# Score blocks in one fill bank beside the projection, and another fill plan, in the gated DeltaNet layers

**Trace summary.** One profiled execution on the slowest core, in us unless ns is written; L12 is line 12 of the kernel. 1 busy time (PEld: TensorE's weight loads), 2 busy tenths in 40 slices (PEclk: granted clock), 3 DMA queues, 4 the chain that ended last, 5 costly groups with the idle time before them and its releaser, 6 DMA issues. The chain is left out here.

```text
span 3544.9 us, 57234 instructions
## 1 busy us (share of the span) xinstructions
PE 3242.1 (91%) x22569; PEld 2092.4 (59%) x22569; DVE 1729.0 (49%) x3559; ACT 1469.5 (41%) x3018; POOL 620.3 (17%) x520
## 2 busy tenths in 40 slices
PE   5679999999999979899789999787999999999989
PEld 2247777777777754455345555344666667666654
DVE  0145566566565641235332334345566666666631
ACT  0225545545455521155322444233555554545420
POOL 0012322322323300011000000001323223222300
PEclk9689999999999999999899998798999999999989
DMA  9620111111111021012211110201111111111130
GB/s 377 249 59 23 54 43 38 48 43 43 44 43 48 27 113 68 15 54 64 105 30 36 39 33 10 92 19 41 43 40 46 46 52 40 47 46 47 28 149 24
DMA packets 208039, 218.49 MB, mean 62 GB/s; under 512 B 18330, under 2 KB 154980, under 8 KB 207652
## 3 DMA queue, kind: packets, MB, share of 16 engines
q1 hardware_dynamic: 207780, 214.90, 18.8%
HBM read 195.21 MB, written 19.66 MB: 61 GB/s over the span
## 5 line engine op out<-in xcount | busy, mean ns | idle before, releaser
L866 PE MATMUL ps<-hT,W 128*128 128x512 f32 (+1 forms) x2688 | 1012.8, 505 | 6.4 <-ACT arena L1075 6.4
L866 PEld LDWEIGHTS ps<-hT,W 128*128 128x128 f32 x2688 | 469.7, 191 | 219.7 <-issue 170.0
L2102 PE MATMUL ps<-arena 128*128 128x512 f32 x1024 | 455.0, 603 | 53.0 <-DMA arena<-in_lru_w_out 24.6
L1265 DVE CAST_PREDICATED arena<-mask,ps 128x384 bf16<-128x384 uint32 x448 | 252.9, 565 | 294.2 <-PE ps L922 202.7
L2102 PEld LDWEIGHTS ps<-arena 128*128 128x128 f32 x1024 | 196.8, 194 | 297.4 <-issue 297.4
L1092 ACT CAST arena<-ps 128x384 bf16<-128x384 f32 x384 | 166.4, 479 | 336.3 <-PE ps L909 335.6
L1267 DVE CAST_PREDICATED arena<-mask,ps 128x384 bf16<-128x384 uint32 x448 | 250.5, 559 | 0.0
L1806 PE MATMUL ps<-hT,W 128*128 128x256 f32 (+1 forms) x640 | 227.9, 495 | 6.3 <-DMA W<-in_att_w_in 6.0
L1377 POOL TENSOR_TENSOR arena<-arena 128x768 f32<-128x768 f32 (+1 forms) x32 | 43.5, 1359 | 995.2 <-ACT arena L1128 995.2
L465 PE MATMUL ps<-hT,W 128*128 128x512 f32 (+1 forms) x576 | 194.5, 500 | 16.3 <-DVE W L1166 10.6
L1240 DVE SCALAR_TENSOR_TENSOR arena<-arena,vec 128x770 f32<-128x770 f32 (+1 forms) x192 | 189.6, 988 | 6.8
(11 more groups left out here) (270 smaller groups left out, 5767.0 us busy)
## 6 DMA issues: line engine op xcount, KB each, us to landing
arena<-in_ada_w SPq DMA_DIRECT2D x24, 2048.0 KB, 19.6
W<-in_gdn_w_in SPq DMA_DIRECT2D x96, 512.0 KB, 4.0
W<-decay_rows SPq DMA_DIRECT2D x64, 384.0 KB, 5.1
arena<-in_gdn_w_out SPq DMA_DIRECT2D x32, 512.0 KB, 12.4
arena<-gated SPq DMA_DIRECT2D x32, 384.0 KB, 10.2
gated<-arena SPq DMA_DIRECT2D x24, 384.0 KB, 2.3
W<-in_lru_w_in SPq DMA_DIRECT2D x16, 512.0 KB, 3.9
W<-in_att_w_in SPq DMA_DIRECT2D x16, 512.0 KB, 5.1
```

The source lines that it names most:

```text
L866: mm = pe.matmul(ps[:, b, 0:t1 - t0], env.W[:, slot, i, :], env.hT[:, i, t0:t1], start=(i == 0), stop=(i == KD - 1))
L1265: dve.copy_predicated(half_cols(Mb[d], s, d), wide(env.m4[:, d, lv]), src_m).then_inc(*inm.up(m, lv, d, "m"))
L2102: return pe.matmul(ps[:, bank(n) + i, :], v.g[:, k, t * P:(t + 1) * P], v.w[:, k, i * 512:(i + 1) * 512], start=(k == 0), stop=(k == KC - 1))
```

**Starting point.**

| | us |
|---|---|
| median of three runs | 3544.84 |
| the profiled execution | 3546.69 |
| its span, first to last instruction | 3544.9 |
| TensorE busy | 3242.1 (91%) |
| VectorE busy | 1729.0 (49%) |
| ScalarE busy | 1469.5 (41%) |
| GpSimd busy | 620.3 (17%) |
| mean granted TensorE clock | 0.955 of full speed |

**Task.**

```python
decay = jnp.exp(jnp.where(incl, gc[..., :, None] - gc[..., None, :], -jnp.inf))
kb = k * beta[..., None]
a_mat = jnp.where(strict, jnp.einsum("bhncd,bhnmd->bhncm", kb, k) * decay, 0.0)
t_mat = a_mat + jnp.eye(cs, dtype=f32)
rhs = jnp.concatenate([v * beta[..., None], kb * jnp.exp(gc)[..., None]], axis=-1)
sol = lax.linalg.triangular_solve(t_mat, rhs, left_side=True, lower=True, unit_diagonal=True)
u, w = sol[..., :dv], sol[..., dv:]
qk = jnp.einsum("bhncd,bhnmd->bhncm", q, k) * decay
...
def step(s, inp):
    v_new = u_i - jnp.einsum("bhcd,bhde->bhce", w_i, s)
    o_i = einsum(q_i, s) + einsum(qk_i, v_new)
    s = s * d_i[..., None, None] + jnp.einsum("bhcd,bhce->bhde", k_i, v_new)
...
o = rmsnorm(o_forward + o_backward, g_norm) * silu(z);  y = o @ w_out
```

**Modification.** The four E now share bank 6 (the slot's `bank`), each behind the ScalarE copy of the one before, and the first projection stands in pieces between them in bank 7 (`BESIDE_E`); E no longer waits for `mtf`. The first E waits for the copy of whatever used bank 6 last in the slot before. `FILL` and `AFTER` are new: fewer fill matmuls up to step 15, more at 17, and t0/t1 at step 18, between the two halves of t3. ScalarE's table change moves from the end of step 18 to the end of step 17. `score` moves on VectorE from step 1 to the end of the slot before, and the masking of `KK` from step 17 of an even slot to step 0 of the odd one.

```diff
-FILL = (10, 8, 4, 5, 5, 4, 5, 5, 3, 5, 5, 4, 5, 5, 5, 4, 7, 0)
-AFTER = {"x": 12, "G": 15, "k": 15, "t": POS - 2}
+FILL = (9, 9, 4, 5, 5, 4, 5, 5, 3, 5, 5, 4, 5, 5, 4, 3, 5, 5)
+AFTER = {"x": 12, "G": 15, "k": 15, "t": POS - 1}
...
-FRONT_OF_E = (6, 3)
+BESIDE_E = {8: (0, 2, 4, 6, 8), 16: (0, 1, 2, 3, 8)}
...
-    bank = 6
...
-        steps = []
+        steps, bank = [], 6
...
-                if use[0] != "E":
-                    last_in[b] = (n, use)
+                last_in[b] = (n, use)
...
-            front = FRONT_OF_E[int(beside[1])]
-            add(beside, bank, 0, front)
+            parts = BESIDE_E[8 if beside[1] == "0" else 16]
             for i in range(4):
-                add(f"E{i}", i)
-            add(beside, bank, front)
-            bank = 13 - bank
+                add(f"E{i}", bank)
+                add(beside, 13 - bank, parts[i], parts[i + 1])
...
-            goal += 99 if p >= POS - 2 else FILL[p] if p < 2 else FILL[p] * share
+            goal += 99 if p == POS - 1 else FILL[p] if p < 2 else FILL[p] * share
...
                     pe.wait_ge(el.sem, el.at(m, 5))
-                    pe.wait_ge(mtf.sem, mtf.at(m - 1, d))
...
-                if p == POS - 1 and m in U:
+                if p == 17 and m in U:
                     hold(env, act)
                     act.preload_act_table_set(LNEXP)
...
                     dve.tensor_tensor(halves(MT[d]), halves(MT[d]), both_banks(d), ALU.add).then_inc(*mtf.up(m, d))
-
-        def score(m):
-
-            for d in BOTH:
-                dve.wait_ge(aev.sem, aev.at(m - 1 if m % 2 == 0 else m - 2, "G1"))
-                c = LO // P
-                dve.tensor_tensor(QKD[m % 2][d][:, c:NT], QKD[m % 2][d][:, c:NT], v.QK[:, c:NT], ALU.mult).then_inc(*qkd.up(m, d))
+                for d in BOTH:
+                    dve.wait_ge(aev.sem, aev.at(m - 1 if m % 2 == 0 else m - 2, "G1"))
+                    c = LO // P
+                    dve.tensor_tensor(QKD[m % 2][d][:, c:NT], QKD[m % 2][d][:, c:NT], v.QK[:, c:NT], ALU.mult).then_inc(*qkd.up(m, d))
...
+                if p == 0 and n % 2 and m in U:
+                    dve.wait_ge(aev.sem, aev.at(n - 1, "G1"))
+                    dve.tensor_tensor(v.KK, v.KK, v.offneg.unsqueeze(1).broadcast_to([P, NT, P]), ALU.mult).then_inc(*kkn.up(m // 2))
...
-                if p == 1 and n in U:
-                    score(n)
...
-                if p == 17 and n % 2 == 0 and n + 2 in U:
-                    dve.wait_ge(aev.sem, aev.at(n, "G1"))
-                    dve.tensor_tensor(v.KK, v.KK, v.offneg.unsqueeze(1).broadcast_to([P, NT, P]), ALU.mult).then_inc(*kkn.up(n // 2 + 1))
```

**Predicted.** TensorE was taken to bound the kernel. Terms 23.4 + 20.9 + 11.9 - 15.1 + 5.4 = 46.5 us on the profiled 3546.7 gave 3593.2, so 3591 against the median; own range 3575 to 3608, wide range 3560 to 3622.

**Effect.** Run time went up by 1.8%.

The changed kernel takes 3610.5 us (median of 4 runs, 3607.8 to 3611.4), the kernel before took 3545.7 beside it; the ratio is 1.0185, 95% interval 1.0168 to 1.0203. It is slower by 65 us where 46.5 us were forecast: the right sign, and 18 us short. The time lies inside the wide range, 3560 to 3622, and just above the forecast's own, 3575 to 3608.

What follows compares the result with a forecast made beforehand.

Steps and rivals of the forecast that it cites:

- (1): Slot end: TensorE idles before t1 and the first E, 23.4 us in layer 0 and 20.9 in layer 3.
- (2): Between the four E: each comes 1.40 us after the last, ScalarE's exp covered by 0.17, so no cost.
- (3): Step 15: less fill while t1 waits for VectorE, so TensorE idles; 11.9 us in the sum.
- (4): Step 12: Z1 and x1 no longer wait for ScalarE's copy of x0; -7.7 us and -7.4 us.
- (5): The four odd slots, n = -1 and 14 of both layers, whose end is a chain: together 5.4 us.
- Rival A: Layer 3's waits behind the first E shrink by at most 19.2 us: 3572, or half, 3582; chance 0.14.
- B: At the slot's end ScalarE is never late, so TensorE doesn't stop at E: 3542 us; chance 0.08.
- C, the clock: A wait at each slot's start lowers TensorE's clock: 46 us more, 3637; chance 0.07.
- D, the table change at double: In its new place ScalarE's table change costs one more 1.28 us load: 36 us more, 3627; chance 0.05.

Runs made afterwards that it cites:

- the run with pieces between: Kernel before, each E still in its own bank, with the projection's front matmuls between the four E instead of ahead of them: ratio 1.0026.
- the fill plan alone: Kernel before with only the change's fill plan from step 2 on and t0/t1 at step 18, E and table change as before: ratio 1.0029.

**Why the prediction was right, and where it missed.**

(1) *The first E.* Right in mechanism and size. Forecast for an even slot of layer 0: 0.21 before t1 and 1.46 before E. The trace has 905.73 to 906.63 for t0 and t1, 0.90 where 0.66 are work, and 906.96 to 908.42: 0.24 and 1.46. Its counterproof is the run with the table at the end. Behind the odd slots of layer 3 E waits less, 0.91 of idle or 1.08 from start to start for a forecast of 1.06, since only t0 has its bank.

(2) *E one behind the other: "cover 0.17: nothing."* This is the step that failed. The exp were never late, as I said. But I counted the time from E to E as a sum of the two kinds in rows of their own, 0.53 + 0.86 = 1.40, and it is 908.42 to 909.92, 1.50, and 1.49 for the next two (909.92, 911.41, 912.90). Term 2 should have read 28 x 3 x 0.10 = 8.4 us, and the run with pieces between measures +9. The last row could have warned: the two X0 instructions behind E3 take 0.70, and two in a row take 0.38 + 0.22 = 0.60. And one use did come late: X1 behind E3 in layer 0, 14 x 0.14 = 2 us, which (2) did not count.

(3) *Less fill in step 15.* The forecast of a wait of about 0.6 at L935 in even slots of layer 0 shows as 0.49 of idle, 0.65 from start to start (897.16 to 897.81), in six full ones, and 0.27 in slot 0; 3.7 us in layer 0. Missed: the odd slots of layer 3, where I had 0.07 before t2. L944 waits 0.33 of idle there, 0.5 from start to start, in 7 slots: 3 us.

(4) *Won at step 12.* L0's 6.4 are 0.2 and L3's 7.5 are 1.1, and the run with that step alone gives 13 to 14 us for a forecast of 15.1. Right in mechanism; by the pairs of that run each won 0.87, where I had 0.96 in layer 0 and 1.23 in layer 3. Why layer 3 won less than its idle time was not followed.

(5) *Ends.* 5.4 forecast. The two slots n = 14 grew by 2.2 and 1.6 us; what the slots n = -1 cost the trace doesn't part from the drift around them.

The sum: forecast pairs +3.2 and +2.6, measured +4.02 and +3.96. Layer 0's missing 0.8 is 0.6 of 6 returns, 0.28 of X1 behind E3 and 0.07 by which the fill plan alone exceeds its count (0.37 for 0.30), less 0.11 at the step from t3 to X0's front, which is gone. Layer 3's missing 1.36 is 0.6 less 0.11 of the same kinds, and 0.9 by which the fill plan alone exceeds its count (0.98 for 0.08): 0.4 of that is at t2, 0.36 at step 12, and the last 0.1 is not assigned. Over seven pairs of each that is 15 us, and the two slots with a low clock add 3.4: 18 us.

*Rival A* did not come: L892 still waits 11.3 us, 14 times, L904 3.9 as before, and L915 4.3 for 4.0. *B* did not come: L850 waits 30 times for L1064. *C, the clock,* came twice in the 28 full slots, not in all: from 297 to 303 us and from 1113 to 1116 the clock reads 0.50, and at the first place four projection instructions take 2.07 us against 1.13. The idle time at the first E just before was 1.53 and 1.29 us; the 26 others, of 0.91 to 1.53, left the clock at 1.00, the one of 1.53 in layer 3 too. It cost 4.8 us, where C had 46. What sets those two apart is open. *D, the table change at double,* is refuted in its own place: L1051 ends at 906.19, the load starts at 906.21 and the next copy at 907.50, 1.31 from end to start. The Trainium skill ("ScalarE: Activation LUTs", What ACT_TABLE_LOAD costs) would have, as an estimate from its drain of 1380 ns, some 1.4 us more there; the measurement decides, as the earlier trace rows did ahead of it. The estimate with the Trainium skill's drain, 3591 + 39 = 3630, would have been as far off as mine, on the other side, but for a reason that isn't there.

There is a second lesson: two of the edits share a place, the bank between the copies and E. In the changed kernel that wait lies under the one for the table change; with the table change away, 8 of the 10 us that neither edit has alone are this wait.

**What to carry to other kernels.**

In this kernel a table change belongs behind the last copy that another engine waits for, and ahead of work that leaves ScalarE idle; moved one step up, 1.0 of its 1.28 us went to TensorE in each slot where X0's front came next. Where E came next the move cost 0.75 a slot in layer 0 and 0.55 in layer 3, since the second E had waited for the table change in its old place. When small pieces of another kind are put between matmuls, count the returns and take their price from a row that has both kinds. When fill is tight, look at what the longest waits stand behind and move one matmul over the border of that step: at step 12 the use that waited for the copy of x0 came a step later, at step 1 the last X1 matmul went behind the first level, so that the cast of `NAT` no longer stood behind its copy. That, and not the layout, gave 41 us here. Sums of waits are comparable only over the same slots: slot -1 of layer 3 has single waits of 1.8 and 2.8 us before (L909, L920) and of 1.8 and 2.5 after (L904, L915), and a window that takes in its end in one kernel alone shows a difference that isn't there.

**What the runs showed of the hardware.**

- A step from the small bf16 matmuls of E to an f32 projection cost TensorE 0.10 us, with no wait shown: 1.06 us from E to E where the parts make 0.96, and 1.50 where they make 1.40. The first projection instruction behind E takes 0.32 us to the next one's start, the others 0.22, and its weight load starts with it and not one instruction ahead (911.93 beside 911.94, and 912.26 for 912.47). X1's first instruction, which had waited 0.04 us for ScalarE, shows the same 0.10, f32 behind f32.
- Here a table load behind a finished copy started 0.02 us after it and held ScalarE for 1.28 us; the copy behind it started 0.01 us after. The earlier trace rows have 0.12 and 0.01.
- The granted clock fell to 0.50 of full speed, the level of 1.2 GHz, behind two of the 28 waits of 0.91 to 1.53 us at the first E, for some 7 and 3 us, and stayed at 1.00 behind the others, equally long ones among them. In the run with the table change at the end, which has waits of 0.2 to 0.3 at the same places, it stayed at 1.00.
